# A three-mixer decoder block on 8 cores: wb2's products behind av's, wb1 and wb0 by column halves in turn, and two more ring slots in the K/V units

## The chip, the cores and the metric

The kernel runs on one Trainium2 chip, as one program on 8 cores. Each core produces 64 of the 512 output rows. The metric is the device time of the slowest core in microseconds (us), the median of several runs.

## The reference

The block computes, in float32, a pre-normed hidden state, one wide input projection, three causal token mixers, a sigmoid-gated merge of their projections, and an output projection on the residual:

```python
h = rms_norm(x, norm_g)
aq, ak, av, ag, bq, bkv, bbg, bg, cu, cg, mg = split(h @ w_in)
oa = diff_attention(qa, ka, va, lam)             # A: two softmax maps per head, 4 heads
oa = rms_norm(oa, a_subln_g) * (1 - lam_init)    # oa[q] needs all 4 heads' P @ V
ya = (oa * silu(ag)) @ w_branch[0]
ob = nsa_attention(...)                          # B: compressed, selected and window attention
yb = (ob * silu(bg)) @ w_branch[1]
oc = pool_mixer(cu, c_w, c_scale)                # C: trailing means of 2, 4, 8, 16 positions
yc = (oc * silu(cg)) @ w_branch[2]
g = sigmoid(mg.reshape(S, 3, D))
merged = g[:, 0] * ya + g[:, 1] * yb + g[:, 2] * yc
out = x + merged @ w_out                         # D = 1024, S = 512, branch width 512
```

## The kernel before

Every core computes the keys and values of all 512 positions (chunks sw, cmp and ak) and everything else for its own 64 rows. Five engines run five programs that wait for one another on semaphores. The order on each engine is written out by hand in the string `SCHEDULE`: each engine walks through its steps and does its part of each, so the order of the steps that an engine shares is its program order.

**Weights.** 43 pieces of 1 MB come from memory in the order of `STREAM`, all from SyncE's queue (SP) at L455, into `ring`, which has `NSLOT` = 7 slots. Piece n goes into the slot that piece n-7 held, and SP waits until that piece is used; its queue is in order, so a waiting load holds up the later ones. `xn` (x with positions on the partitions, two loads of 1 MB) and `xr` come by ScalarE's queue (L599, L600).

**K/V units.** The keys and values need more accuracy than one pass gives, so their weights are split into a high and a low part, in `kv_hi` and `kv_lo` (4 units of 512 columns each). The last to use them is the step `kv ak 7`.

**The stages around the change.** Names of steps, in TensorE's order:
- `sc h`, `mx h`, `ps h`, `pt h` are scores, maximum and exponential, scaling, and transposed fold of the map of head h of mixer A. PE's part of `sc` is L1075 to L1190, DVE's of `ps` L899 and L900, PE's of `pt` L1205 (products with `fold`). `Pr` has two halves, used in turn.
- `own mg2.i` (L1067) is a fourth of the projection for the merge gate of mixer C; the stages before it run such pieces between steps that wait for another engine.
- `wx k` (L1235), k = 0 to 7, is the attention map times x (mixer A's values are not formed: the map meets x first, and the weight `av` after it). `wxd k` (L603) is ScalarE's copy of its result into `PHT`.
- `own av.i` (L1030) is PHT times the weight av, for two of the four heads; it needs both weight pieces. Behind it come `oas` (squares on ACT L615, sum on DVE, power on POOL) and `oan` (DVE L911, L914), the norm and gate of mixer A, then `otr` (PE L1083, transposes) and `otd` (ACT L701), which give `oA`.
- `own wb2.i` and `own wb1.i` (L1035) are mixers C and B (`oC`, `oBg`) times their branch weights, 512 columns at a time, two of the four row blocks of the contraction per piece. `own wb0.i` (L1043) is mixer A (`oA`) times its weight, by halves: piece i makes half of the columns over all four row blocks, and needs both weight pieces.
- `merge 2`, `merge 1` (DVE L957, L960) and `merge0 h` (L965, L968) multiply the products by the gates and add them up in `acc`.
- `mtr h` (PE L1083, ACT L730) transposes a half of `acc` into `mT`. `own wo.i` is the output projection: wo.0 and wo.1 (L1050) need only mtr 0, wo.2 and wo.3 (L1061) need mtr 1 and the last weight piece. `final h` (DVE L975) adds the residual, and two queues store the result.

`TAIL_BANK` and `ALTERNATING` say which PSUM bank a product goes to: wb1, wb0 and wo have banks of their own once the wx results are copied, all the others alternate between banks 4 and 5, and wait for the last but one.

Of the kernel before, what the change touches and what calls it, by code (L numbers as in the profile page):

```python
# [48 lines left out]
def hybrid_trunk(nc, xh, swh, xs_a, xs_b, wst, misc_in, late_in, xr_in, xn_in, out):  # L49
# [78 lines left out]
    with ctx:  # L128
        def sem(name):
            return ctx.enter_context(nc.semaphore(name))  # L130
# [603 lines left out]
        def _(dve):  # L734
# [5 lines left out]
            for step in steps:  # L740
# [237 lines left out]
        def _(pe):  # L978
# [9 lines left out]
            def own_piece(name):  # L988
                c, i = chunk_of(name), int(name.split(".")[1])
                w = ring[:, slot_of(name), :]  # L990
# [30 lines left out]
                elif c == "av":  # L1021

                    wait_loaded(pe, "av.1")
                    pe.wait_ge(wx_drained, NK)
# [6 lines left out]
                elif c in ("wb1", "wb2"):  # L1031
                    for k in range(2 * i, 2 * i + 2):
                        for n in range(2):
                            o = (k % 2) * D + n * BW
# [310 lines left out]
```

## Time and profile before

| | us |
|---|---|
| median of 3 runs | 206.71 (206.03 to 208.11) |
| the profiled execution, its own time | 205.29 |
| its span on the slowest core (core 4 of 8; the others 201.6 to 203.5) | 203.7 |
| TensorE busy within the span | 192.4 (94%) |
| VectorE, ScalarE, GpSimd busy | 80.3, 68.7, 33.2 |

The span runs from the first to the last instruction on the slowest core; the execution's own time holds 1.6 us more around it. The granted TensorE clock of the profiled cores is 0.990 to 1.000 of full speed. All stages named below are those of core 4. Most of PE's time is gapless, so the time is read from where it waits.

### The profile page before, as it was taken

Reading aid. Unit: us, or ns where it says so; the run is one execution under the profiler, and the core shown is the slowest. Engines: PE = TensorE matmul, PEld = TensorE weight load, DVE = VectorE, ACT = ScalarE, POOL = GpSimd, SP = SyncE. Lnnn points to the kernel's source line nnn. Section 1 sums busy time; section 2 is a strip of 40 time slices with the busy share of each in tenths; the row PEclk is TensorE's granted clock in tenths of the full one; section 3 lists DMA queues with packets and bytes.
Section 4 is the critical chain, followed back from the end, with each engine's and each line's share of the span. In section 5 each row is a group of like instructions: output and inputs, shape, how many; then the busy total and the mean of one; then the engine's idle time right before and its main releaser. Section 6 shows DMA issues by size and latency. Waiting matters only on the chain.

```text
span 203.7 us, 3542 instructions; the slowest of 8 cores (201.6 to 203.7 us)
## 1 busy us (share of the span) xinstructions
PE 192.4 (94%) x1138; PEld 127.9 (63%) x1138; DVE 80.3 (39%) x167; ACT 68.7 (34%) x145; POOL 33.2 (16%) x53
## 2 busy tenths in 40 slices
PE   7999779899999999999999999999999999987893
PEld 7788558665678656564766755454746486872661
DVE  0557656267655756252222020464365101004301
ACT  3457801484134452430322354423523012211000
POOL 6100662562200040000000016143000000001000
PEclk9999996999999999999999999999999999999999
DMA  6999999999999509903999997999999994305942
GB/s 139 265 319 331 351 330 344 323 341 348 338 346 338 214 0 264 333 24 132 245 306 343 333 370 282 283 338 312 354 346 310 299 343 134 156 3 187 267 167 52
DMA packets 8258, 53.51 MB, mean 263 GB/s; under 512 B 944, under 2 KB 1200, under 8 KB 2224
## 3 DMA queue, kind: packets, MB, share of 16 engines
q1 hardware_dynamic: 7504, 50.39, 75.0%
q10 hardware_dynamic: 736, 2.88, 4.7%
q8 instruction: 10, 0.16, 0.3%
q14 instruction: 8, 0.07, 0.1%
HBM read 53.01 MB, written 0.26 MB: 262 GB/s over the span
## 4 chain that ended last, share of the span: by engine, by line
PE 80%; DMA 11%; SPq 2%; issue 2%; ACT 2%; DVE 1%; POOL 0%; DVEq 0%; ACTq 0%; POOLq 0%
DMA ring<-wst 11%; PE PS L1067 11%; PE PS L1075 8%; PE PS L1011 8%; PE PS L1077 8%; PE PS L1076 8%; PE PS L1235 7%; PE PS L1083 4%; PE PS L1016 4%; PE PS L1020 3%; PE PS L1205 2%; PE PS L1050 2%; PE PS L1218 2%; PE PS L1035 2%; PE PS L1030 2%
## 5 line engine op out<-in xcount | busy, mean ns | idle before, releaser
L1067 PE MATMUL PS<-ring,ho 128*64 128x512 f32 x96 | 22.9, 602 | 0.0
L1011 PE MATMUL PS<-ring,ho 128*64 128x256 f32 x160 | 19.0, 384 | 3.2 <-DMA ring<-wst 2.6
L481 POOL TENSOR_SCALAR st<-st 128x4 f32<-128x4 f32 (+3 forms) x12 | 3.2, 267 | 110.5 <-DVE st L806 63.1
L1075 PE MATMUL PS<-kv_hi,hT_hi 128*128 128x512 f32 x48 | 20.7, 431 | 0.0
L1076 PE MATMUL PS<-kv_lo,hT_hi 128*128 128x512 f32 x48 | 19.4, 405 | 0.0
L1077 PE MATMUL PS<-kv_hi,hT_lo 128*128 128x512 f32 x48 | 19.4, 404 | 0.0
L669 ACT ACTIVATE Pr<-PS,st 128x512 f32<-128x512 f32 x12 | 8.2, 687 | 29.3 <-DVE st L890 19.9
L1011 PEld LDWEIGHTS PS<-ring,ho 128*64 128x64 f32 x160 | 11.4, 137 | 10.0 <-issue 5.9
L1235 PE MATMUL PS<-WT,xn_sb 128*128 128x256 f32 x64 | 14.3, 382 | 0.0
L482 POOL TENSOR_TENSOR st<-st,half_pow 128x4 f32<-128x4 f32 (+3 forms) x12 | 14.0, 1168 | 1.8
L1235 PEld LDWEIGHTS PS<-WT,xn_sb 128*128 128x128 f32 x64 | 12.0, 190 | 3.2 <-issue 1.6
L890 DVE TENSOR_REDUCE st<-PS 128x1 f32<-128x512 f32 x12 | 8.3, 689 | 12.7 <-PE PS L1190 12.3
L738 DVE TENSOR_TENSOR kv_lo<-ring,kv_hi 128x512 fp32r<-128x512 f32 x12 | 8.1, 689 | 11.2 <-ACT kv_hi L562 11.1
L1067 PEld LDWEIGHTS PS<-ring,ho 128*64 128x64 f32 x96 | 6.1, 136 | 9.4 <-issue 8.9
L1077 PEld LDWEIGHTS PS<-kv_hi,hT_lo 128*128 128x128 f32 x48 | 9.3, 194 | 2.4
L1076 PEld LDWEIGHTS PS<-kv_lo,hT_hi 128*128 128x128 f32 x48 | 9.5, 197 | 2.0
L1075 PEld LDWEIGHTS PS<-kv_hi,hT_hi 128*128 128x128 f32 x48 | 9.5, 198 | 1.9
L744 DVE SCALAR_TENSOR_TENSOR hT_lo<-head,hT_hi 128x512 fp32r<-128x512 f32 x8 | 6.0, 750 | 10.8 <-ACT hT_hi L552 10.8
L603 ACT ACTIVATE PHT<-PS,head 128x256 f32<-128x256 f32 x8 | 3.8, 473 | 18.5 <-PE PS L1235 18.5
L806 DVE TENSOR_REDUCE st<-sqk 128x4 f32<-128x256 f32 (+1 forms) x10 | 5.2, 522 | 8.8 <-ACT sqk L595 8.7
L552 ACT ACTIVATE hT_hi<-head 128x512 fp32r<-128x512 f32 x8 | 5.7, 718 | 7.6 <-DMA head<-xs_b 3.1
L562 ACT ACTIVATE kv_hi<-ring 128x512 fp32r<-128x512 f32 x12 | 7.3, 624 | 2.5 <-PE PS L1077 2.4
(232 smaller groups left out, 323.6 us busy)
## 6 DMA issues: line engine op xcount, KB each, us to landing
ring<-wst SPq DMA_DIRECT2D x43, 1024.0 KB, 11.5
head<-xs_b SPq DMA_DIRECT2D x2, 1024.0 KB, 12.5
xn_sb<-xn ACTq DMA_DIRECT2D x2, 1024.0 KB, 15.1
head<-xs_a SPq DMA_DIRECT2D x3, 512.0 KB, 7.4
misc_sb<-misc SPq DMA_DIRECT2D x1, 928.0 KB, 16.1
late_sb<-late ACTq DMA_DIRECT2D x1, 384.0 KB, 9.4
head<-xh SPq DMA_DIRECT2D x1, 280.0 KB, 3.4
head<-swh SPq DMA_DIRECT2D x1, 256.0 KB, 3.9
```

Of the source, the lines that this page charges most:

```text
L482: return pool.tensor_tensor(dst, dst, half_pow[0:dst.shape[0], :].broadcast_to(list(dst.shape)), ALU.pow)
L669: act.activation(Pr[:, n % 2, :], map_bank(a), ACT.Exp, bias=negmax[:, n % 2:n % 2 + 1], accum_out=rowsum[:, n % 2:n % 2 + 1]).then_inc(ex ...
L738: return dve.tensor_tensor(dst, src, hi.bitcast(F32), ALU.subtract)
L890: dve.tensor_reduce(negmax[:, n % 2:n % 2 + 1], map_bank(a), AX.X, ALU.max, negate=True).then_inc(maxed, 1)
L1011: ins = pe.matmul(bank[rows_(m), 0:HB], ho[:, k, HALO:QH], w[:, o:o + HB], start=k == 0, stop=k == NK - 1)
L1016: ins = pe.matmul(bank[rows_(m), 0:HID], X[:, l, m, :], w[:, o:o + HID], start=l == 0, stop=l == LP - 1)
L1067: ins = pe.matmul(bank[rows_(n), :], ho[:, k, HALO:QH], w[:, o:o + BW], start=k == 0, stop=k == NK - 1)
L1075: pe.matmul(o, s[0], m[0], start=start, stop=False)
L1076: pe.matmul(o, s[0], m[1], start=False, stop=False)
L1077: return pe.matmul(o, s[1], m[0], start=False, stop=stop)
L1083: ins = pe.transpose(tr_bank[0:v.shape[1], i * n:(i + 1) * n], v, ident[0:n, 0:n])
L1235: ins = pe.matmul(wx_bank(a), xn[:, t, a * P:(a + 1) * P], WT[:, t, :, :].rearrange("p h q -> p (h q)"), start=t == 0, stop=t == NT - 1)
```

## The change

It moves steps in `SCHEDULE` and pieces in `STREAM`, splits wb1 by column halves as wb0 is, and gives the ring two more slots. No product is added or left out.
- wb2.0 (between pt 1 and pt 2) and wb2.1 (between wx 2 and wx 3) go behind av.1. `merge 2` follows oan on DVE.
- The order behind them is otr, wb1.0, wb0.0, wb1.1, mtr 0, wb0.1, wo.0, mtr 1, wo.1, wo.2, wo.3. Before it was wb1.0, wb1.1, otr, wb0.0, wb0.1, mtr 0, wo.0. Here wb1.i and wb0.i are column halves i, and `merge1 h` works on one half as `merge0 h` does.
- av's products wait for the copies of wx one by one (`wx_drained` k + 1) in place of all 8 ahead of the first.
- `more` lies in the memory of kv_hi and kv_lo and holds two pieces. mg2.3 and av.0 are loaded into it once all K/V products are made (`KV_ALL`); from av.1 on a piece is loaded behind the one 9 earlier in the stream.

```diff
 STREAM = """...
-    mg1.1 mg1.2 mg1.3 cu.0 cu.1 mg2.0 mg2.1 wb2.0 mg2.2 mg2.3 wb2.1 av.0 av.1 wb1.0 wb1.1 wb0.0 wb0.1 wo.0 wo.1 wo.2 wo.3""".split()
+    mg1.1 mg1.2 mg1.3 cu.0 cu.1 mg2.0 mg2.1 mg2.2 mg2.3 av.0 av.1 wb2.0 wb2.1 wb1.0 wb0.0 wb1.1 wb0.1 wo.0 wo.1 wo.2 wo.3""".split()
 ITEM = 2048
+FIRST_MORE = "mg2.3"
...
 SCHEDULE = """
...
-    final 0, final 1, own wo.2, own wo.3
+    own wo.0, mtr 1, own wo.1, own wo.2, final 0, own wo.3, final 1
...
-    NSLOT, NUNIT = 7, 4
+    NSLOT, NMORE, NUNIT = 7, 2, 4
...
-        kv_hi, kv_lo = sb("kv_hi", [P, NUNIT, UNIT], F32R), sb("kv_lo", [P, NUNIT, UNIT], F32R)
+
+        early = ExitStack()
+        kv_hi, kv_lo = sb("kv_hi", [P, NUNIT, UNIT], F32R, early), sb("kv_lo", [P, NUNIT, UNIT], F32R, early)
+        early.close()
+        more = sb("more", [P, NMORE, ITEM], F32)
...
+        slots, behind, loads = [], [], []
+        for n in range(len(STREAM)):
+            m = n - STREAM.index(FIRST_MORE)
+            behind.append(None if n < 2 or 0 <= m < NMORE else n - NSLOT - (NMORE if m >= 0 else 0))
+            slots.append(NSLOT + m if 0 <= m < NMORE else n if n < NSLOT else slots[behind[n]])
+            loads.append(len([1 for i in range(2, n + 1) if slots[i] == slots[n]]))
+
         def slot_of(name):
-            return STREAM.index(name) % NSLOT
+            return slots[STREAM.index(name)]
...
         def half_bank(c, h):
 
-            return (own_bank(c) if h == 0 else PS[:, B_OWN + (0 if c == "wb0" else 1), :])[:, 0:HB]
+            return (own_bank(c) if h == 0 else PS[:, {"wb1": 2, "wb0": B_OWN, "wo": B_OWN + 1}[c], :])[:, 0:HB]
...
-                if NSLOT <= n < NSLOT + 2:
+                if n >= NSLOT and behind[n] is None:
+
+                    sp.wait_ge(kv_made, KV_ALL)
+                elif NSLOT <= n < NSLOT + 2:
...
                 elif n >= NSLOT:
-                    was = STREAM[n - NSLOT]
+                    was = STREAM[behind[n]]
...
-                    elif c == "av":
-
-                        wait_own(sp, "av.1")
+                    elif c in ("av", "wb1"):
+
+                        wait_own(sp, f"{c}.1")
                     else:
                         wait_own(sp, was)
-                sp.dma_start(ring[:, n % NSLOT, :], wst[n - 2]).then_inc(ring_in[n % NSLOT], 16)
+                sp.dma_start(slot_view(slots[n]), wst[n - 2]).then_inc(ring_in[slots[n]], 16)
...
-                    if a == 1:
-                        link(dve.tensor_tensor(acc[:, :], acc[:, :], y_[:, :], ALU.add))
-                elif kind == "merge0":
+                elif kind in ("merge1", "merge0"):
+                    b = int(kind[5])
                     h = slice(a * HB, (a + 1) * HB)
-                    wait_own(dve, f"wb0.{a}")
-                    dve.wait_ge(mg_done, MGS.index("mg0") + 1)
-                    link(dve.scalar_tensor_tensor(y_[:, h], S[0][:, h], 1.0, half_bank("wb0", a), ALU.add, ALU.mult))
+                    wait_own(dve, f"wb{b}.{a}")
+                    dve.wait_ge(mg_done, MGS.index(f"mg{b}") + 1)
+                    link(dve.scalar_tensor_tensor(y_[:, h], S[b][:, h], 1.0, half_bank(f"wb{b}", a), ALU.add, ALU.mult))
...
-                    pe.wait_ge(wx_drained, NK)
                     for k in range(NK):
-                        wk = ring[:, slot_of(f"av.{k // 4}"), :]
+                        pe.wait_ge(wx_drained, k + 1)
+                        wk = slot_view(slot_of(f"av.{k // 4}"))
...
-                elif c == "wb0":
-
-                    wait_loaded(pe, "wb0.1")
+                elif c in ("wb0", "wb1"):
+
+                    wait_loaded(pe, f"{c}.{1 - i}")
                     for k in range(4):
-                        wk = ring[:, slot_of(f"wb0.{k // 2}"), :]
+                        wk = slot_view(slot_of(f"{c}.{k // 2}"))
                         for n in range(2):
                             o = (k % 2) * D + n * BW + i * HB
-                            ins = pe.matmul(half_bank(c, i)[rows_(n), :], oA[:, k, :], wk[:, o:o + HB], start=k == 0, stop=k == 3)
+                            ins = pe.matmul(half_bank(c, i)[rows_(n), :], oT[int(c[2])][:, k, :], wk[:, o:o + HB], start=k == 0, stop=k == 3)
```

In `SCHEDULE` the end of the text now reads, from oas on: "oas, oan, own wb2.0, own wb2.1, otr, otd, merge 2, own wb1.0, own wb0.0, merge1 0, merge0 0, own wb1.1, mtr 0, merge1 1, own wb0.1, merge0 1, own wo.0, mtr 1, own wo.1, own wo.2, final 0, own wo.3, final 1".

How it moves instructions, with three places shown.

TensorE from pt 1 to the last wx before (L1205 is pt, L1035 with oC is wb2, L1067 is mg2, L1235 is wx):

```order
L1205 MATMUL PS<-fold,Pr 128x64 x4
L1035 MATMUL PS<-ring,oC 64x512 x4
L1205 MATMUL PS<-fold,Pr 128x64 x4
L1067 MATMUL PS<-ring,ho 64x512 x4
L1205 MATMUL PS<-fold,Pr 128x64 x4
L1067 MATMUL PS<-ring,ho 64x512 x4
L1235 MATMUL PS<-WT,xn_sb 128x256 x12
L1035 MATMUL PS<-ring,oC 64x512 x4
```

and in the changed kernel (L1225 is pt, L1087 mg2, L1255 wx):

```order
L1225 MATMUL PS<-fold,Pr 128x64 x8
L1087 MATMUL PS<-ring,ho 64x512 x4
L1225 MATMUL PS<-fold,Pr 128x64 x4
L1087 MATMUL PS<-more,ho 64x512 x4
L1255 MATMUL PS<-WT,xn_sb 128x256 x32
```

pt 2 now follows pt 1 at once, and nothing stands between wx 2 and wx 3.

TensorE from av to wo.3 before (L1030 av, L1035 with oBg wb1, L1083 with zag otr, L1043 wb0, L1083 with acc mtr, L1050 and L1061 wo):

```order
L1030 MATMUL PS<-ring,PHT 64x128 x32
L1035 MATMUL PS<-ring,oBg 64x512 x8
L1083 MATMUL PS<-ident,zag 128x128 x2
L1043 MATMUL PS<-ring,oA 64x256 x16
L1083 MATMUL PS<-ident,acc 128x128 x2
L1050 MATMUL PS<-ring,mT 64x256 x8
L1083 MATMUL PS<-ident,acc 128x128 x2
L1050 MATMUL PS<-ring,mT 64x256 x8
L1061 MATMUL PS<-ring,mT 64x256 x16
```

and in the changed kernel from behind av on (L1055 is wb2, L1063 the halves of wb1 with oBg and of wb0 with oA):

```order
L1055 MATMUL PS<-ring,oC 64x512 x8
L1103 MATMUL PS<-ident,zag 128x128 x2
L1063 MATMUL PS<-ring,oBg 64x256 x8
L1063 MATMUL PS<-ring,oA 64x256 x8
L1063 MATMUL PS<-ring,oBg 64x256 x8
L1103 MATMUL PS<-ident,acc 128x128 x2
L1063 MATMUL PS<-ring,oA 64x256 x8
L1070 MATMUL PS<-more,mT 64x256 x8
L1103 MATMUL PS<-ident,acc 128x128 x2
L1070 MATMUL PS<-more,mT 64x256 x8
L1081 MATMUL PS<-ring,mT 64x256 x16
```

wb2 stands where wb1 stood, wb1 is cut in two and laid around wb0.0, and mtr 0 has wb0.1 behind it in place of wo.0.

VectorE before, from merge 2 (L957 into acc) to the end:

```order
L957 SCALAR_TENSOR_TENSOR acc<-S,PS 128x512
L905 TENSOR_REDUCE st<-sqk 128x2
L911 TENSOR_TENSOR y_<-PS,st 128x256
L914 TENSOR_TENSOR zag<-zag,y_ 128x256
L957 SCALAR_TENSOR_TENSOR y_<-S,PS 128x512
L960 TENSOR_TENSOR acc<-acc,y_ 128x512
L965 SCALAR_TENSOR_TENSOR y_<-S,PS 128x256
L968 TENSOR_TENSOR acc<-acc,y_ 128x256
L965 SCALAR_TENSOR_TENSOR y_<-S,PS 128x256
L968 TENSOR_TENSOR acc<-acc,y_ 128x256
L975 TENSOR_TENSOR acc<-PS,xr_sb 128x256 x2
```

and in the changed kernel (L926 to L935 are oas and oan, L977 merge 2, L984 and L987 the half merges):

```order
L926 TENSOR_REDUCE st<-sqk 128x2
L932 TENSOR_TENSOR y_<-PS,st 128x256
L935 TENSOR_TENSOR zag<-zag,y_ 128x256
L977 SCALAR_TENSOR_TENSOR acc<-S,PS 128x512
L984 SCALAR_TENSOR_TENSOR y_<-S,PS 128x256
L987 TENSOR_TENSOR acc<-acc,y_ 128x256
L984 SCALAR_TENSOR_TENSOR y_<-S,PS 128x256
L987 TENSOR_TENSOR acc<-acc,y_ 128x256
L984 SCALAR_TENSOR_TENSOR y_<-S,PS 128x256
L987 TENSOR_TENSOR acc<-acc,y_ 128x256
L984 SCALAR_TENSOR_TENSOR y_<-S,PS 128x256
L987 TENSOR_TENSOR acc<-acc,y_ 128x256
```

merge 2 comes behind oan, and merge 1's two whole instructions have become four halves, one of each merge in turn with those of merge0.

## Rows read from the trace of the kernel before

**Rows 1.** Page: the span, and TensorE's busy time.
```profile
span 203.7 us, 3542 instructions; the slowest of 8 cores (201.6 to 203.7 us)
PE 192.4 (94%) x1138; PEld 127.9 (63%) x1138; DVE 80.3 (39%) x167; ACT 68.7 (34%) x145; POOL 33.2 (16%) x53
```

**Rows 2.** Timeline of PE, 154 to 204: start, length, line, operands, count, [idle before].
```profile
154.75 1.94 PE L1035 MATMUL PS<-ring,oC 128*64 128x512 f32 x8
156.62 1.10 PE L1205 MATMUL PS<-fold,Pr 128*128 128x64 f32 x8
162.43 5.45 PE L1235 MATMUL PS<-WT,xn_sb 128*128 128x256 f32 x24
167.80 1.94 PE L1035 MATMUL PS<-ring,oC 128*64 128x512 f32 x8
169.67 8.90 PE L1235 MATMUL PS<-WT,xn_sb 128*128 128x256 f32 x40
179.29 3.71 PE L1030 MATMUL PS<-ring,PHT 128*64 128x128 f32 x64 [0.72 <-ACT PHT L603]
182.80 3.63 PE L1035 MATMUL PS<-ring,oBg 128*64 128x512 f32 x16
186.91 0.41 PE L1083 MATMUL PS<-ident,zag 128*128 128x128 f32 x2 [0.48 <-DVEq L915]
188.11 3.67 PE L1043 MATMUL PS<-ring,oA 128*64 128x256 f32 x32 [0.79 <-ACT oA L701]
191.71 0.44 PE L1083 MATMUL PS<-ident,acc 128*128 128x128 f32 x2
192.78 1.95 PE L1050 MATMUL PS<-ring,mT 128*64 128x256 f32 x16 [0.62 <-ACT mT L730]
194.65 0.44 PE L1083 MATMUL PS<-ident,acc 128*128 128x128 f32 x2
196.80 3.62 PE L1061 MATMUL PS<-ring,mT 128*64 128x256 f32 x32
```

**Rows 3.** Timeline, DVE, the scaling that the third A transpose waits for.
```profile
154.25 0.55 DVE L900 TENSOR_SCALAR Pr<-Pr,st 128x512 f32<-128x512 f32 x1
```

**Rows 4.** Timeline, DVE and ACT between PE's last stages, 186 to 193.
```profile
186.13 0.42 DVE L914 TENSOR_TENSOR zag<-zag,y_ 128x256 f32<-128x256 f32 x1 [0.20 <-DVE y_ L911]
186.96 0.69 DVE L957 SCALAR_TENSOR_TENSOR y_<-S,PS 128x512 f32<-128x512 f32 x1 [0.40 <-DVE zag L914]
187.47 0.38 ACT L701 ACTIVATE oA<-PS 128x256 f32<-128x256 f32 x1 [3.94 <-PE PS L1083]
190.23 0.42 DVE L965 SCALAR_TENSOR_TENSOR y_<-S,PS 128x256 f32<-128x256 f32 x1 [1.70 <-PE PS L1043]
190.76 0.42 DVE L968 TENSOR_TENSOR acc<-acc,y_ 128x256 f32<-128x256 f32 x1
192.25 0.38 ACT L730 ACTIVATE mT<-PS 128x256 f32<-128x256 f32 x1 [4.39 <-PE PS L1083]
```

**Rows 5.** Timeline of SP's queue, the issues of wo.1 to wo.3: start, length.
```profile
183.08 0.80 SPq L455 DMA_DIRECT2D ring<-wst  x2
184.79 0.33 SPq L455 DMA_DIRECT2D ring<-wst  x1
```

**Rows 6.** DMA issues, 184 to 186: wo.3 alone, KB, us to landing.
```profile
ring<-wst SPq DMA_DIRECT2D x1, 1024.0 KB, 11.6
```

**Rows 7.** Timelines of SP's and ACT's queues: the loads of wb2.0, and of xn.
```profile
124.91 0.33 SPq L455 DMA_DIRECT2D ring<-wst  x1
132.48 0.99 ACTq L599 DMA_DIRECT2D xn_sb<-xn  x2
```

**Rows 8.** Tile xn_sb: landing times of its two loads, us after issue.
```profile
DMA to landing us min/median/max: 12.1/15.1/18.1
```

**Rows 9.** Windows: length, busy PE, PEld, DVE, ACT, POOL, PEclk, DMA share, GB/s.
```profile
122.00:126.00 4.00, 4.00 (x26) 2.05 (x22) 0.43 (x1) 1.46 (x4) 3.30 (x3) 1.00 0.68 266
130.00:134.00 4.00, 4.00 (x32) 2.64 (x29) 2.35 (x5) 1.50 (x4) 1.48 (x2) 1.00 1.00 344
```

More of the change, by code:

```diff
@@ L38 @@
     ktr ak 3, drain cu, cpt, ktd ak 3, pool, drain pool, pv 2, gtr cg, drain pv2, cw, sc 0, mx 0, sc 1, mx 1, drain cw, sc 2, own mg2.0, ps 0,
-    own mg2.1, pt 0, mx 2, ps 1, ptd 0, sc 3, pt 1, ps 2, mx 3, own wb2.0, pt 2, own mg2.2, ps 3, ptd 1, pt 3, ptd 2, own mg2.3, ptd 3, wx 0,
-    wxd 0, wx 1, wxd 1, wx 2, own wb2.1, wxd 2, wx 3, drain mg2, wx 4, wx 5, wxd 3, wx 6, wxd 4, wx 7, wxd 5, wxd 6, wxd 7, merge 2, own av.0,
-    own av.1, own wb1.0, oas, own wb1.1, oan, otr, otd, merge 1, own wb0.0, merge0 0, own wb0.1, mtr 0, merge0 1, own wo.0, mtr 1, own wo.1,
-    final 0, final 1, own wo.2, own wo.3
+    own mg2.1, pt 0, mx 2, ps 1, ptd 0, sc 3, pt 1, ps 2, mx 3, pt 2, own mg2.2, ps 3, ptd 1, pt 3, ptd 2, own mg2.3, ptd 3, wx 0, wxd 0,
+    wx 1, wxd 1, wx 2, wxd 2, wx 3, drain mg2, wx 4, wx 5, wxd 3, wx 6, wxd 4, wx 7, wxd 5, wxd 6, wxd 7, own av.0, own av.1, oas, oan,
+    own wb2.0, own wb2.1, otr, otd, merge 2, own wb1.0, own wb0.0, merge1 0, merge0 0, own wb1.1, mtr 0, merge1 1, own wb0.1, merge0 1,
+    own wo.0, mtr 1, own wo.1, own wo.2, final 0, own wo.3, final 1
 """
@@ L107, in drains_dve @@
                 yield f"wb{s[1]}"
-            elif s[0] == "merge0" and s[1] == 1:
-                yield "wb0"
+            elif s[0] in ("merge0", "merge1") and s[1] == 1:
+                yield f"wb{s[0][5]}"
     DVE_DRAINED = list(drains_dve())
@@ L245, in hybrid_trunk @@
         swh_in = sem("swh_in")
-        ring_in = [sem(f"ring_in{i}") for i in range(NSLOT)]
+        ring_in = [sem(f"ring_in{i}") for i in range(NSLOT + NMORE)]
         misc_done, late_done, xr_done, stored = sem("misc_done"), sem("late_done"), sem("xr_done"), sem("stored")
@@ L275, in linker, with slot_view @@
             return link
-        def slot_of(name):
-            return STREAM.index(name) % NSLOT
+        slots, behind, loads = [], [], []
[4 more added lines that the diff above has]
+            loads.append(len([1 for i in range(2, n + 1) if slots[i] == slots[n]]))
+        def slot_of(name):
+            return slots[STREAM.index(name)]
+        def slot_view(i):
+            if i < NSLOT:
+                return ring[:, i, :]
+            return more[:, i - NSLOT, :]
         def wait_loaded(eng, name):
             n = STREAM.index(name)
-            eng.wait_ge(ring_in[n % NSLOT], 16 * (n // NSLOT + (0 if n % NSLOT < 2 else 1)))
+            eng.wait_ge(ring_in[slots[n]], 16 * loads[n])
         def wait_own(eng, name):
@@ L334, in raw_of @@
             name = f"{c}.{k // per}"
-            return name, ring[:, slot_of(name), (k % per) * UNIT:(k % per + 1) * UNIT]
+            return name, slot_view(slot_of(name))[:, (k % per) * UNIT:(k % per + 1) * UNIT]
         def unit(c, k):
@@ L968, in _ @@
                     link(dve.tensor_tensor(acc[:, h], acc[:, h], y_[:, h], ALU.add))
-                    dve.sem_inc(merged, 1)
+                    if b == 0:
+                        dve.sem_inc(merged, 1)
                 elif kind == "final":
@@ L989, in own_piece @@
                 c, i = chunk_of(name), int(name.split(".")[1])
-                w = ring[:, slot_of(name), :]
+                w = slot_view(slot_of(name))
                 bank = own_bank(c)
@@ L1030, in own_piece @@
                             ins = pe.matmul(bank[rows_(m), i * P:(i + 1) * P], PHT[:, k, h, :], wk[:, o:o + P], start=k == 0, stop=k == NK - 1)
-                elif c in ("wb1", "wb2"):
+                elif c == "wb2":
                     for k in range(2 * i, 2 * i + 2):
@@ L1056, in own_piece @@
                     for j in (2, 3):
-                        wk = ring[:, slot_of(f"wo.{j}"), :]
+                        wk = slot_view(slot_of(f"wo.{j}"))
                         for kk in range(2):
```

9 lines of the change are left out of this document (4 added, 5 removed).

## The prediction

> **What bounds the kernel now.** I read the page first: PE is busy 192.4 of 203.7 us [rows 1], so the time is the sum of PE's work and the few places where it waits. Then PE's timeline over the last quarter, where all moved steps lie. The reader should look there at two things: from 154.75 to the end of wx one step starts where the last ends, and behind wx the brackets name four stretches in which PE stands still [rows 2]. They are 0.72 us before av (the copy of the last wx result), 0.48 before otr (the norm of mixer A), 0.79 before wb0 (ACT's copy of oA) and 0.62 before wo.0 (ACT's copy of mT), 2.61 us in all. No load stops PE in this stretch, but one is close: wo.3 was issued at 184.79 and took 11.6 us [rows 5, 6], so it landed at 196.39, and the products that need it began at 196.80 [rows 2]. That is a margin of 0.41 us, which matters for a change that wants PE there sooner.
>
> **wb2.0 and wb2.1 leave their places.** Each took 1.87 us (154.75 to 156.62, 167.80 to 169.67) [rows 2]. The second stood between two wx steps that wait for nothing recent, so wx closes up by 1.87. The first covered a wait. pt 2 needs DVE's scaling of the third map, which ended at 154.25 + 0.55 = 154.80 [rows 3], and PE is now there at 154.75. What a result of another engine takes to start PE is bounded by two rows: the mT copy ended at 192.63 and PE went on at 192.78 (0.15) [rows 2, 4]; the gate product ended at 186.55 and otr began at 186.91 (0.36) [rows 2, 4]. The scaling signals directly, without the second instruction that oan has, so I take 0.2: pt 2 begins at 155.0, a new gap of 0.25 (0.2 to 0.4). pt 3's scaling was done long before: mg2.2 (some 1.87 like its kind) still stands between pt 2 and pt 3. So wx begins at 162.43 - 1.62 = 160.8 and ends at 178.57 - 1.62 - 1.87 = 175.08 (178.57 is av's start less its 0.72).
>
> **av waits copy by copy.** The last copy comes 0.72 after the end of wx, but the products of k = 7 are the last eighth of av.0. av took 182.80 - 179.29 = 3.51 [rows 2], so they come 7/8 of 1.76 = 1.54 us after av's start. The 0.72 is gone: **-0.72**. The price is a wait on 15 more groups of products. Below zero it can't go, since an added wait frees nothing. The near row for nothing is wx, whose eight steps each carry such a wait: 24 instructions took 167.80 - 162.43 = 5.37, the same 0.22 each as within a step. The upper bound is what a change of step costs elsewhere: a wb2 piece alone took 1.87, half of wb1's unbroken 3.63 is 1.82 [rows 2], so 0.055 each and 0.8 in all. The waits are met long before, so I lean to wx's row: **+0.1**. Nothing else is queued behind them that another engine wants sooner.
>
> **wb2 behind av.** It takes wb1's place as the cover of the norm chain: wb1 was 3.63 and otr began 7.62 after av's start (186.91 - 179.29). wb2 has the same shape and count, so the 0.48 before otr stays, and otr comes at 175.08 + 7.62 + 0.1 = 182.8. Two pieces of 1.87 in a row should take 3.63 like wb1, so **-0.11**. On DVE merge 2 now follows oan as merge 1 did; it is done at about 186.96 + 0.69 - 4.1 = 183.55 [rows 4], and the first to wait for it is wb0.0, at 185.0.
>
> **wb1 and wb0 by halves.** otr's 0.38 ends at 183.2. Then wb1.0 runs while ACT copies oA. Before, wb0 could begin 1.20 after otr's start, so oA is there at 184.0, and wb0.0 comes only after a half of wb1, 3.67 / 2 = 1.83 later, at 185.0. **-0.79**. Then wb1.1 to 188.7 and mtr 0. mtr 0 needs merge0 0: in the trace DVE started on a half 0.29 after it was made (188.11 + 1.83 = 189.94, then 190.23), ended the second instruction at 191.18, and with 0.36 to PE that is 1.60 behind the end of the half [rows 2, 4]. wb0.0 ends at 186.85, so mtr 0 may begin at 188.45, and wb1.1 ends at 188.7: covered, by 0.25. mtr 0's copy took 1.07 to wo.0 (191.71 to 192.78); wb0.1 now lies over it for 1.83: **-0.62**. mtr 1 needs merge0 1 at 190.9 + 1.60 = 192.5, and wo.0 lasts to 192.8. wo itself keeps its order.
>
> Halving wb1 costs what the same columns cost wb0: 3.67 against 3.63, **+0.04** [rows 2]. That row also speaks on a rule. The Trainium skill (Perfetto Trace Analysis, Optimizing Tensor Performance) says that larger matmuls are more efficient than smaller ones where possible, which speaks against this half of the change; by the rows its price is 0.04 us, not the 0.79 that the split covers.
>
> **Loads.** SP's queue issues mg2.2 where wb2.0 was issued, at 124.91 [rows 7]; mg2.3 and av.0 go right after it, their slots being free since kv ak 7, which lies ahead of mg1.0 in PE's order, while the issue at 124.91 waited for mg1.1. All pieces to wo.0 come no later than before. At the end wo.1 and wo.2 still wait for av.1 and wo.3 waits for wb2.0 in the place of wb1.0; all that is earlier by 4.1 us, so wo.3 is issued at 180.7 and lands at 192.3. Its products are due at 194.9. The margin grows from 0.41 to 2.6 us, since only PE's wb2 work, not the load, was moved behind the issue. The other queue is ACT's: xn was issued at 132.48 with landing times up to 18.1 us [rows 7, 8], to about 151, and wx needs it at 160.8. By 132.5 SP has now issued two pieces more. If they all stood in one line ahead of xn, 2 MB at 344 GB/s [rows 9] is 6.1 us: 157.0, still 3.8 ahead. ACT's and POOL's own orders keep their sequence.
>
> In a sentence apart: the Trainium skill (DMA: Bandwidth & Descriptors, Queues, rings and completion order) says that each DMA engine takes packets from the queues in turn, by which a longer line on SP's queue would not delay xn at all (151, not 157).
>
> **The sum.** -0.72 - 0.79 - 0.62 + 0.25 + 0.1 - 0.11 + 0.04 = -1.85 us. Read by start times: wo.0 at 190.9 in place of 192.78. The profiled execution has 205.29 us with a span of 203.7 [rows 1]; it would be 203.4 with a span of 201.85. The median of the runs stood 1.42 above that execution, and I take the same 1.85 off it: 206.71 - 1.85 = 204.86, say 204.8.
>
> **The rivals.**
> *The covers are too thin.* Two new covers have 0.25 and 0.3 us to spare, and DVE has two instructions more in that stretch, all linked. If each half merge took 0.3 longer to answer, PE would lose some 0.1 to 0.5 at mtr 0 and mtr 1; with av's waits at their upper 0.8 and pt 2's gap at 0.4 the gain falls to 0.5 or so. For it: nothing in the trace shows such dense waits in av, where a product takes only 55 ns. Against: the lags are measured on the same instructions. 205.3 to 206.3, taken as 205.7.
> *The load margin counted.* The unprofiled runs are 0.7 to 2.8 us over the profiled one, and in that one wo.3 had 0.41 us to spare. If in the others it came late by a microsecond, PE waited there, and the change takes that too: 206.71 - 1.85 - 1.0 = 203.9. For it: the thin margin. Against: no profiled core shows such a wait, and the loads that end the first stage could spread the runs just as well.
> *xn comes late, and it gets slower.* One mechanism: the deeper line on SP's queue starves ACT's queue between 125 and 160, and wx 0 waits. It decides from a landing at 160.8; it eats the whole gain at 162.7, and makes the kernel 1% slower (208.8) at 164.7, 13.7 us later than now. For it: the DMA engines are busy all through 130 to 134 [rows 9]. Against: 13.7 us at 344 GB/s are 4.7 MB, and 2 MB are added, part of them in time that was free (the engines were 0.68 busy from 122 to 126 [rows 9]). I give it 0.04, as 208.
> *The change is not what it says.* The two slots bring nothing in themselves, as no load stopped PE before; if wb2's place were all that counts, the gain without the halves would be 0.72 - 0.25 - 0.1 + 0.11 = 0.5, 206.2. But the order of PE shows the halves in their new places, so I give it no chance of its own.
>
> **How the numbers follow.** The forecast, -1.4 to -2.3, has 0.57; thin covers 0.21; the load margin 0.18; xn late 0.04. A measurement of this kernel can tell about 1% (2.07 us) from no change. The forecast lies just inside that: of its 0.57 I put 0.23 beyond 1%, and all of the load case, 0.41; slower has the 0.04 and a little for what I can't see, 0.05; the rest, 0.54, is within. The range runs from the load case, 203.7, to the upper end of thin covers, 206.3, with about 1 in 10 left out.
>
> **What the profile will show.** Right: no wait of PE before av; 0.4 to 0.5 before otr; none before the first product with oA and before wo.0; wb2.0 and wb2.1 gone from before wx; a small gap before pt 2; wo.3's landing over 2 us before its use; wx ending near 175.1 if the first 150 us are unchanged. Wrong: av over 3.8 us (its waits cost); a gap before mtr 0 or mtr 1 put down to DVE (thin covers); wx waiting for xn; or a first stage that differs by more than all this.

## The result and the profile after

| | before | changed |
|---|---|---|
| median of 6 runs, us | 206.34 (205.68 to 208.11) | 203.65 (202.77 to 204.53) |
| profiled execution, its own time, us | 205.29 | 202.77 |
| its span on the slowest core, us | 203.7 | 201.2 |

The ratio is 0.9865, with a 95% interval of 0.9817 to 0.9913: some 2.7 us less. The forecast was 204.8, 1.85 us less than before. The direction held and the size did not; 203.65 lies just under the range's low end of 203.7.

The changed kernel's page shows the same busy time of PE in a shorter span, so by the page all that went is time in which PE stood (before: [rows 1]); the starts below say more than that:

```profile
span 201.2 us, 3595 instructions; the slowest of 8 cores (199.7 to 201.2 us)
PE 192.4 (96%) x1154; PEld 129.5 (64%) x1154; DVE 81.3 (40%) x169; ACT 68.7 (34%) x145; POOL 32.5 (16%) x53
```

PE's timeline of the changed kernel, core 6, answers to [rows 2] (start, length, line, operands, count, [idle before]). L1225 is pt, L1087 mg2, L1255 wx, L1050 av, L1055 wb2, L1103 otr and mtr, L1063 the halves of wb1 (oBg) and wb0 (oA), L1070 and L1081 wo:

```profile
153.93 2.20 PE L1225 MATMUL PS<-fold,Pr 128*128 128x64 f32 x16
156.06 1.94 PE L1087 MATMUL PS<-ring,ho 128*64 128x512 f32 x8
...
160.83 14.08 PE L1255 MATMUL PS<-WT,xn_sb 128*128 128x256 f32 x64
174.84 1.09 PE L1050 MATMUL PS<-more,PHT 128*64 128x128 f32 x16
...
178.39 3.60 PE L1055 MATMUL PS<-ring,oC 128*64 128x512 f32 x16
182.48 0.41 PE L1103 MATMUL PS<-ident,zag 128*128 128x128 f32 x2 [0.49 <-DVEq L936]
182.93 1.95 PE L1063 MATMUL PS<-ring,oBg 128*64 128x256 f32 x16
184.67 1.93 PE L1063 MATMUL PS<-ring,oA 128*64 128x256 f32 x16
186.40 1.93 PE L1063 MATMUL PS<-ring,oBg 128*64 128x256 f32 x16
188.26 0.44 PE L1103 MATMUL PS<-ident,acc 128*128 128x128 f32 x2
188.62 1.95 PE L1063 MATMUL PS<-ring,oA 128*64 128x256 f32 x16
190.40 1.90 PE L1070 MATMUL PS<-more,mT 128*64 128x256 f32 x16
...
194.38 3.62 PE L1081 MATMUL PS<-ring,mT 128*64 128x256 f32 x32
```

Two things are to be seen. Of the four brackets only that before otr is left (0.49). And the steps between are shorter than the prediction made them. Its own steps, measured start to start, so that no modelled end enters:

| stretch | before | changed | difference | predicted |
|---|---|---|---|---|
| pt 1 to wx 0 | 8.61 | 6.90 | -1.71 | -1.62 |
| wx 0 to av | 16.86 | 14.01 | -2.85 | -2.59 |
| av | 3.51 | 3.55 | +0.04 | +0.10 |
| wb2 (before: wb1) to otr | 4.11 | 4.09 | -0.02 | 0 |
| otr to wo.0 (changed: with wb1 in it) | 5.87 | 7.92 | +2.05 | +2.26 |
| wo.0 to wo.2 | 4.02 | 3.98 | -0.04 | 0 |
| sum | | | -2.53 | -1.85 |

From mg2.0's start (148.32, and 148.42 in the changed kernel) to wo.2's start that is 48.48 against 45.96 us. The start of mg2.0 is 0.1 later, and the tail behind wo.2 is the same, so the whole 2.5 us of the span lie in these rows. It is no accident of one core: the same stretch is 48.47 to 48.50 us on all eight cores before and 45.94 to 45.96 on all eight of the changed kernel. The +2.26 is the prediction's own: -0.79 and -0.62, and 3.67 for wb1. The difference to the forecast, 0.68, lies in the second row (0.26), the fifth (0.21) and in small pieces. The medians differ by 2.69; the 0.16 beyond the trace is well within the interval.

### The profile page after: what moved, and what is told of

Its sections match the earlier page's. It is cut to its first block, busy times and chain, and to the rows that moved or that the text cites. A ratio compares the mean times of both kernels' runs of the same rounds, so it can differ in the third digit from the quotient of the medians.

```text
span 201.2 us, 3595 instructions; the slowest of 8 cores (199.7 to 201.2 us)
## 1 busy us (share of the span) xinstructions
PE 192.4 (96%) x1154; PEld 129.5 (64%) x1154; DVE 81.3 (40%) x169; ACT 68.7 (34%) x145; POOL 32.5 (16%) x53
## 4 chain that ended last, share of the span: by engine, by line
PE 80%; DMA 11%; SPq 2%; issue 2%; ACT 1%; DVE 1%; POOL 0%; DVEq 0%; ACTq 0%; POOLq 0%
PE PS L1087 11%; DMA ring<-wst 11%; PE PS L1031 8%; PE PS L1095 8%; PE PS L1097 8%; PE PS L1096 8%; PE PS L1255 7%; PE PS L1103 4%; PE PS L1063 4%; PE PS L1036 4%; PE PS L1040 3%; PE PS L1225 2%; PE PS L1238 2%; PE PS L1050 2%; PE PS L1070 2%; PE PS L1081 2%
## 5 line engine op out<-in xcount | busy, mean ns | idle before, releaser
L1087 PE MATMUL PS<-ring,ho 128*64 128x512 f32 x88 | 21.0, 601 | 0.0
L1031 PEld LDWEIGHTS PS<-ring,ho 128*64 128x64 f32 x160 | 11.4, 136 | 9.2 <-issue 5.1
L1255 PE MATMUL PS<-WT,xn_sb 128*128 128x256 f32 x64 | 14.1, 381 | 0.0
L1255 PEld LDWEIGHTS PS<-WT,xn_sb 128*128 128x128 f32 x64 | 12.1, 190 | 2.4 <-issue 0.8
L911 DVE TENSOR_REDUCE st<-PS 128x1 f32<-128x512 f32 x12 | 8.3, 689 | 12.7 <-PE PS L1210 12.3
L1087 PEld LDWEIGHTS PS<-ring,ho 128*64 128x64 f32 x88 | 5.6, 136 | 8.7 <-issue 8.3
L926 DVE TENSOR_REDUCE st<-sqk 128x2 f32<-128x256 f32 x1 | 0.4, 420 | 19.7 <-ACT sqk L636 19.7
```

What stands on the lines that cost most here:

```text
L911: dve.tensor_reduce(negmax[:, n % 2:n % 2 + 1], map_bank(a), AX.X, ALU.max, negate=True).then_inc(maxed, 1)
L1031: ins = pe.matmul(bank[rows_(m), 0:HB], ho[:, k, HALO:QH], w[:, o:o + HB], start=k == 0, stop=k == NK - 1)
L1087: ins = pe.matmul(bank[rows_(n), :], ho[:, k, HALO:QH], w[:, o:o + BW], start=k == 0, stop=k == NK - 1)
L1255: ins = pe.matmul(wx_bank(a), xn[:, t, a * P:(a + 1) * P], WT[:, t, :, :].rearrange("p h q -> p (h q)"), start=t == 0, stop=t == NT - 1)
```

## The experiments

All kernels were timed or profiled beside the kernel before. "Stage" is the stretch from mg2.0's start to wo.2's start. Four of them (wb2.1 moved alone, mtr 0, half of wb1.0, mg2.2) have one profiled execution and no timing; they are read by the trace alone, where the stage of one kernel agrees within 0.02 us on all eight cores (wb2.1 moved alone: on six, and two cores began wo.2 0.15 later).

**Av's wait undone.** Is 0.98, what the stretch from wx to av lost beyond wb2.1's 1.87, all av's wait?

```diff
-                        pe.wait_ge(wx_drained, k + 1)
+                        pe.wait_ge(wx_drained, NK)
```

> The changed kernel with one part undone: av waits for all eight copies of wx ahead of its first product. Theory B (a removed wait gives back its bracket, as the prediction had it): from wx's first product to av's first 14.01 + 0.72 = 14.73 us, and the kernel loses 0.72. Theory R (a removed wait gives back its bracket and the run-in, since in an unbroken stream the next step starts before the modelled end of the last): 14.01 + 0.98 = 14.99, and av itself 3.51 in place of 3.55. If it is 14.73, the other 0.26 of that stretch came from wx closing up over wb2.1's place. Whole time: 0.989 to 0.991 of the kernel before by either.

PE's timeline, wx, av and wb2:

```profile
161.22 14.08 PE L1255 MATMUL PS<-WT,xn_sb 128*128 128x256 f32 x64
176.01 1.09 PE L1050 MATMUL PS<-more,PHT 128*64 128x128 f32 x16 [0.72 <-ACT PHT L624]
...
179.53 3.63 PE L1055 MATMUL PS<-ring,oC 128*64 128x512 f32 x16
```

wx to av is 176.01 - 161.22 = 14.79, so the wait costs 0.78, its bracket and 0.06. My theory of a run-in of 0.26 fell: the other 0.20 went with the place of wb2.1. av took 3.52, so the fifteen added waits cost 0.03. The time was 0.9921 of before (0.9886 to 0.9957), with the expected 0.989 to 0.991 inside the interval.

**The same part done alone**, in the kernel before.

```diff
-                    pe.wait_ge(wx_drained, NK)
                     for k in range(NK):
+                        pe.wait_ge(wx_drained, k + 1)
```

> The kernel before with one part done alone: av waits for the copies of wx one by one. Theory B: 0.72 less 0.04 for the added waits, from mg2.0's start to wo.2's start 48.48 - 0.68 = 47.80 us, 0.9967 of before. Theory R: 48.48 - 0.94 = 47.54, 0.9954 of before.

```profile
162.54 5.45 PE L1235 MATMUL PS<-WT,xn_sb 128*128 128x256 f32 x24
...
178.61 3.71 PE L1030 MATMUL PS<-ring,PHT 128*64 128x128 f32 x64
```

wx, with wb2.1 in it, to av is 16.07 against 16.86: 0.79. The stage went from 48.48 to 196.13 - 148.42 = 47.71, 0.77 less. Both directions agree at 0.78, nearer to the bracket than to my 0.98. Timed it was 0.9972 (0.9947 to 0.9998).

**wb2.1 moved out of wx, and nothing else**, in the kernel before.

```diff
-    ... own mg2.3, ptd 3, wx 0, wxd 0, wx 1, wxd 1, wx 2, own wb2.1, wxd 2, ...
+    ... own mg2.3, ptd 3, own wb2.1, wx 0, wxd 0, wx 1, wxd 1, wx 2, wxd 2, ...
```

> The kernel before with one move alone: wb2.1 from between wx 2 and wx 3 to ahead of wx 0. No wait is touched. Theory K (a change from one kind of product to another costs PE about 0.1 us, so an interruption of wx costs more than wb2.1's own 1.87): from mg2.3's start to av's start shorter by 0.1 to 0.2 us; wx in one piece takes 14.0 to its modelled end plus the 0.78 of av's wait. Rival: nothing, the 0.2 that the changed kernel gained there came from elsewhere.

mg2.3, wb2.1, wx and av:

```profile
161.68 1.94 PE L1067 MATMUL PS<-ring,ho 128*64 128x512 f32 x8
163.45 1.89 PE L1035 MATMUL PS<-ring,oC 128*64 128x512 f32 x8
165.26 14.08 PE L1235 MATMUL PS<-WT,xn_sb 128*128 128x256 f32 x64
180.06 3.71 PE L1030 MATMUL PS<-ring,PHT 128*64 128x128 f32 x64 [0.72 <-ACT PHT L603]
```

No wait was touched, and PE needed less for the same products. From wb2.1's start to av's it is 16.61, where wx with wb2.1 inside took 16.86 [rows 2]; mg2.3 took 1.77 in place of the 1.87 of a piece that stands alone. Together 0.35, more than the 0.1 to 0.2 expected. wx in one piece takes 14.80, as in the kernel with av's wait undone. The kind of product changes two times fewer in this order, so a change costs PE some 0.1 to 0.2 us here, and an interruption of wx costs 1.87 and some 0.2. By "kind" I mean the weights in the rows, `128*128` for wx and `128*64` for mg2, wb2 and av: mg2.3 and wb2.1 are of one kind. What in the change costs, no run shows. This profile's own time (205.98) is no verdict: its mg2.0 began at 149.44, 1.1 late, and its core had a granted clock of 0.71 from 144 to 146 us and 0.50 from 146 to 148, ahead of the stretch that is read here.

**mtr 0 behind wb0.1 again**, in the changed kernel.

```diff
-    own wb1.1, mtr 0, merge1 1, own wb0.1, merge0 1,
+    own wb1.1, merge1 1, own wb0.1, mtr 0, merge0 1,
```

> The changed kernel with mtr 0 put behind wb0.1 again, so that wo.0 waits for ACT's copy of mT. Undoing av's wait showed what such a wait costs: 0.78 us for a bracket of 0.72. Theory: bracket 0.62 plus some 0.07, so from otr's start to wo.0's start 7.92 + 0.69 = 8.61 us. Rival (the run-in is 0.2 or more here, because more than the brackets came back in the tail): 8.75 or above.

otr, mtr 0 and wo.0:

```profile
181.75 0.41 PE L1103 MATMUL PS<-ident,zag 128*128 128x128 f32 x2 [0.49 <-DVEq L936]
...
189.25 0.44 PE L1103 MATMUL PS<-ident,acc 128*128 128x128 f32 x2
190.32 1.95 PE L1070 MATMUL PS<-more,mT 128*64 128x256 f32 x16 [0.62 <-ACT mT L751]
```

otr to wo.0 is 8.57, so mtr 0's place is worth 0.65: bracket 0.62 and 0.03. The cover for oA can be read too: from otr's start to the next product it took 1.20 before (186.91 to 188.11 [rows 2]) and takes 0.45 now (182.48 to 182.93), 0.75 for a bracket of 0.79. That leaves 7.92 - 5.87 + 0.65 + 0.75 = 3.45 us for wb1's two halves, less than the 3.67 that the prediction took. In the changed kernel a half stands 1.74 and 1.73 behind the last (182.93, 184.67, 186.40), 3.47 for a pair; the prediction took 1.83 from the busy time of a run that began from standstill.

**Two slots given to the kernel before, in its own order.** Did unprofiled runs wait for wo.3, whose margin was 0.41?

```diff
+FIRST_MORE = "mg2.3"
...
-    NSLOT, NUNIT = 7, 4
+    NSLOT, NMORE, NUNIT = 7, 2, 4
...
-                    was = STREAM[n - NSLOT]
+                    was = STREAM[behind[n]]
```

> The kernel before, its order untouched, with two more slots in the memory of the K/V units: wo.0 to wo.2 are loaded before av ends, wo.3 right behind av.1, so wo.3 lands about 5 us earlier and its margin grows from 0.41 to 5 us or more. Theory L (in runs without a profile wo.3 came late, and the change took that wait too): 0.5 to 1.5 us faster, 0.993 to 0.998 of before. Theory R or B: PE's timeline is as before, and the time too, 1.000 within 0.002.

The load of wo.3 alone (KB, us to landing), issued at 183.20:

```profile
ring<-wst SPq DMA_DIRECT2D x1, 1024.0 KB, 5.5
```

It landed at 188.7 in place of 196.4, due at 196.9, and the time was 1.0013 of before (0.9989 to 1.0037). The rival that the load margin counted is excluded: eight us of margin are worth nothing.

**The changed order on seven slots.**

```diff
-            behind.append(None if n < 2 or 0 <= m < NMORE else n - NSLOT - (NMORE if m >= 0 else 0))
-            slots.append(NSLOT + m if 0 <= m < NMORE else n if n < NSLOT else slots[behind[n]])
+            behind.append(None if n < 2 else n - NSLOT)
+            slots.append(n % NSLOT)
```

> The changed order with the ring's seven slots alone, nothing in the memory of the K/V units. The prediction said that the slots bring nothing in themselves. By that theory PE's timeline stays as in the changed kernel, 0.9865 of before. The rival says that wb2 behind av needs them: wb0.1 and wo.0 are issued only after av.1 (178.4), wo.3 only after wb1.1 (188.3); a load needs at least 5.9 us, so wb0.0, due at 184.7, waits some 0.5 to 2 us for wb0.1, and wo.2, due at 194.4, waits 1 to 3 us for wo.3. In all 1.5 to 4 us given back: 0.993 to 1.005 of before.

The time was 1.0224 of before (1.0184 to 1.0263), worse than either theory. On core 1, the slowest, SP's issue of wo.3 and its landing time:

```profile
188.24 0.33 SPq L476 DMA_DIRECT2D ring<-wst  x1
```

```profile
ring<-wst SPq DMA_DIRECT2D x1, 1024.0 KB, 10.7
```

PE's last step there, and below it the same step of core 4 and of core 0:

```profile
199.04 5.88 PE L1081 MATMUL PS<-ring,mT 128*64 128x256 f32 x32 [4.66 <-DMA ring<-wst]
```

```profile
194.04 3.67 PE L1081 MATMUL PS<-ring,mT 128*64 128x256 f32 x32 [1.66 <-DMA ring<-wst]
```

```profile
194.99 5.22 PE L1081 MATMUL PS<-ring,mT 128*64 128x256 f32 x32 [2.44 <-DMA ring<-wst]
```

188.24 + 10.7 = 198.94, and PE went on at 199.04 after 4.66 us. I had the wait's size at 1 to 3 us; it was 1.7 to 4.7. The wait of wb0.0 for wb0.1 came on four cores, 0.36 to 0.84 us. What I hadn't at all is the 5.88 us of the last 32 products, which take 3.62 in the changed kernel. The windows of core 1 show it (length, busy PE, PEld, DVE, ACT, POOL, granted clock, DMA share, GB/s):

```profile
194.00:196.00 2.00, 0.38 (x4) 0.00 (x0) 0.00 (x0) 0.00 (x0) 0.00 (x0) 1.00 0.99 410
196.00:198.00 2.00, 0.00 (x0) 0.00 (x0) 0.00 (x0) 0.00 (x0) 0.00 (x0) 0.68 0.49 197
...
200.00:202.00 2.00, 2.00 (x12) 1.24 (x10) 0.00 (x0) 0.00 (x0) 0.00 (x0) 0.50 0.00 0
```

The granted clock went from 1.00 through 0.68 to 0.50, from 2.4 to 1.2 GHz, while PE stood, and stayed there for most of the products behind. On core 0 it fell about when the products began again: 0.69 from 194 to 196 us, 0.50 from 196 to 198. All five cores that waited 2.44 to 4.66 us needed 5.22 to 5.88 for these products; the three that waited 1.66, 1.95 and 2.21 needed 3.67. So the two slots are worth 3.6% in this order, a part of it by the clock, and nothing in the old one.

**One slot more than seven.**

```diff
-    NSLOT, NMORE, NUNIT = 7, 2, 4
+    NSLOT, NMORE, NUNIT = 7, 1, 4
...
-        more = sb("more", [P, NMORE, ITEM], F32)
+        more = sb("more", [P, 2, ITEM], F32)
```

> The changed kernel with one slot more than seven in place of two. The last piece, wo.3, is then issued when wb2.1 is used (182.0), 1.7 us later than with two slots and 6 earlier than with none. With seven, wo.3 came 1.7 to 4.7 us late. Theory (the time goes by when the last load is issued): wo.3 lands 182.0 + 11.6 = 193.6, due at 194.4: no wait or one below 1 us, 0.986 to 0.992 of before. Rival: the queue of four loads behind av.1 sets the landing, not the issue of the last one: 1 to 3 us of wait as with seven, 1.00 or more.

wo.2's start, and wo.3's load, issued at 182.00:

```profile
194.93 3.67 PE L1081 MATMUL PS<-ring,mT 128*64 128x256 f32 x32 [0.46 <-DMA ring<-wst]
```

```profile
ring<-wst SPq DMA_DIRECT2D x1, 1024.0 KB, 12.8
```

182.00 + 12.8 = 194.8, against a use at about 194.3: 0.46 us of wait here, 1.00 on core 4, 0.79 on core 2, 0.66 on core 7 and none on the other four. The time was 0.9921 (0.9894 to 0.9949), above the changed kernel's 0.9866. So the time goes by when the last piece is issued. It landed 10.7 to 13.1 us behind its issue here, and I took 11.6. That distance is no constant: with seven slots it was 7.7 to 10.7 us, and 5.5 where no other piece was on its way.

**Half of wb1.0 ahead of otr**, in the changed kernel.

```diff
-    own wb2.0, own wb2.1, otr, otd, merge 2, own wb1.0, ...
+    own wb2.0, own wb2.1, pre wb1.0, otr, otd, merge 2, own wb1.0, ...
...
+                if kind == "pre":
+                    own_piece(a, (0, 1))
+                elif kind == "own":
+                    own_piece(a, (2, 3) if a == "wb1.0" else range(4))
```

> The changed kernel with the first two of the four row blocks of wb1.0 ahead of otr and the other two behind it. That fills the 0.49 us before otr. The second half, 0.9 us, and otr's 0.37 must cover the 1.20 that oA takes, which leaves 0.07. Theory: no bracket before otr, from av's start to wo.0's start 15.56 - 0.49 - 0.07 + 0.08 for the added change of product kind = 15.1 us. Rival (the cover behind otr is too thin): a new bracket of 0.1 to 0.4 before the first product with oA, and 15.2 to 15.5.

```profile
174.50 1.09 PE L1050 MATMUL PS<-more,PHT 128*64 128x128 f32 x16
...
178.05 3.60 PE L1055 MATMUL PS<-ring,oC 128*64 128x512 f32 x16
181.48 1.03 PE L1063 MATMUL PS<-ring,oBg 128*64 128x256 f32 x8
182.44 0.44 PE L1104 MATMUL PS<-ident,zag 128*128 128x128 f32 x2
182.81 1.08 PE L1063 MATMUL PS<-ring,oBg 128*64 128x256 f32 x8
183.72 1.90 PE L1063 MATMUL PS<-ring,oA 128*64 128x256 f32 x16
...
189.42 1.90 PE L1070 MATMUL PS<-more,mT 128*64 128x256 f32 x16
```

No bracket is left, on either side of otr. av to wo.0 is 14.92 against 15.56: 0.64 for a bracket of 0.49, more than the 0.46 expected. The 0.08 that I added for a change of kind is not there: the products of wb2 and wb1 are of one kind (`128*64`) and differ only in their columns, and wb2's two pieces run into wb1.0 in 3.43 us (178.05 to 181.48), 0.17 less than their busy time.

**mg2.2 between pt 1 and pt 2**, in the changed kernel.

```diff
-    ... pt 1, ps 2, mx 3, pt 2, own mg2.2, ps 3, ptd 1, pt 3, ...
+    ... pt 1, ps 2, mx 3, own mg2.2, pt 2, ps 3, ptd 1, pt 3, ...
```

> The changed kernel with mg2.2 between pt 1 and pt 2, and pt 3 right behind pt 2. The wait for the third map's scaling is covered again, and pt 3's scaling is some 0.5 us old by then. Theory: from pt 1's start to wx's start 6.90 - 0.16 = 6.74 us, less another 0.1 as one change of product kind goes. Rival: pt 3 now waits for its own scaling, 6.9 or more.

```profile
153.47 1.00 PE L1225 MATMUL PS<-fold,Pr 128*128 128x64 f32 x8
...
156.26 2.00 PE L1225 MATMUL PS<-fold,Pr 128*128 128x64 f32 x16
...
160.06 14.08 PE L1255 MATMUL PS<-WT,xn_sb 128*128 128x256 f32 x64
```

pt 1 to wx is 6.59 against 6.90: 0.31, for a wait that shows no bracket at all. It was hidden in the row of 16 products in 2.20 us, where here 16 take 2.00 and their starts 1.93. I had expected 0.16 for the wait and 0.1 for one change of kind fewer. But both orders change kind equally often between pt 1 and wx, so the 0.31 is the wait's alone.

**The changed kernel again, and three covers at once.** The third cover is before the pooling products (lines of `SCHEDULE` joined):

```diff
-    own cu.0, ktr ak 2, ks ak 3, cps, own cu.1, kn ak 3, drain pv1, ktd ak 2, ktr ak 3, drain cu, cpt, ktd ak 3,
+    own cu.0, ks ak 3, cps, own cu.1, kn ak 3, drain pv1, drain cu, ktr ak 2, ktd ak 2, ktr ak 3, cpt, ktd ak 3,
```

> The changed kernel once more, beside the two below. By its trace, 2.5 us less than the kernel before: 0.9878. If something outside the tail had helped its first runs (0.9865), it would not repeat.

> The changed kernel with three more waits covered: half of wb1.0 ahead of otr (0.64 us less in its own trace), mg2.2 between pt 1 and pt 2 (0.32 less), and ktr ak 2 moved behind cu.1, with ScalarE's copy of U ahead of that of ktr ak 2, to cover the 0.48 that PE waits for U ahead of the pooling products. Theory: the three add up, from mg2.0's start to wo.2's start 45.0 us, no bracket ahead of the pooling products, 0.64 + 0.32 + 0.5 = 1.5 us less than the changed kernel, 0.980 to 0.982 of before. Rival: ScalarE is now late with the copies that sc 0 needs, and a wait before sc 0 takes the 0.5 back: 0.983 of before.

The changed kernel came to 0.9866 (0.9829 to 0.9903), 202.61 us: the first result repeats. With three covers it was 0.9831 (0.9796 to 0.9867), 201.82 us: 0.8 less, where 1.5 was expected. The stage is 45.01, as the two single traces add up to. The third cover gave nothing. Its PE rows (the step behind the pooling products, mg2.0, wo.2), and ACT's:

```profile
143.29 0.65 PE L1246 MATMUL PS<-T 128*64 128x256 f32 x4 [0.29 <-ACT T L708]
...
148.16 3.65 PE L1087 MATMUL PS<-ring,ho 128*64 128x512 f32 x16
...
193.17 3.62 PE L1081 MATMUL PS<-ring,mT 128*64 128x256 f32 x32
```

```profile
141.00 0.68 ACT L680 ACTIVATE U<-PS,st 80x512 f32<-80x512 f32 x1 [5.22 <-PE PS L1040]
...
141.58 0.58 ACT L642 ACTIVATE KA_hi<-PS 128x512 fp32r<-128x512 f32 x1
...
142.06 1.09 ACT L708 ACTIVATE T<-PS 32x128 f32<-32x128 f32 x4
```

and PE in the changed kernel's second trace:

```profile
141.97 1.08 PE L1263 MATMUL PS<-late_sb,U 80*128 80x64 f32 x8 [0.48 <-ACT U L680]
...
147.75 3.65 PE L1087 MATMUL PS<-ring,ho 128*64 128x512 f32 x16
```

The 0.48 for U is gone, and 0.29 came for ScalarE's copy of the compressed map (L708), which now stands behind the copies of U and of KA_hi. cu.0's start to mg2.0's start is 14.34 (133.82 to 148.16) against 14.33 (133.42 to 147.75). Up to the pooling products the new order gains 0.44 (8.11 against 8.55 from cu.0's start), and the steps behind them, up to sc 0, lose it again, 0.36 of it before pv 2. So the wait that I feared before sc 0 came three steps earlier. This version is faster than the kernel before. Against the changed kernel its stage is 0.93 shorter (45.01 against 45.94), by the two other covers; the 0.8 between the medians is hardly clear of the noise, and the intervals overlap.

## Why the prediction missed

The waits went and stayed where the prediction had them; what failed is the size of terms, nearly all in the same direction: the change gained more than it allowed. The step that failed most is the closing up of wx, and next to it the price of wb1's halves.

- **-0.72 for av's wait:** 0.78 by two experiments. The part was right, the bracket is a little short of the price.
- **wb2.1's 1.87:** 2.07. "wx closes up by 1.87" left out that the interruption itself costs, 0.20 here by the kernel with av's wait undone, and 0.25 with wb2.1 moved alone, where no wait changed. A stretch of wx that is broken costs more than its products: in one piece it takes 14.80 with av's wait behind it, and 16.86 with wb2.1 inside, 2.06 more for a piece of 1.87.
- **+0.25 at pt 2:** net 0.16 (1.87 less 1.71). The wait itself is worth 0.31, more than the 0.25 that was forecast and within its 0.2 to 0.4; the other 0.15 came back as at wx, since wb2.0 no longer parts pt 1 from pt 2.
- **+0.1 for the waits in av:** 0.03 to 0.04. The near row (wx) was the right one, the upper bound of 0.8 far off.
- **-0.79 and -0.62:** mtr 0's place is worth 0.65, the cover for oA 0.75. But wb1's halves were given 1.83 each, from 3.67 / 2, a busy time with a modelled end, where [rows 2] show 3.60 from start to start, and a run without a standing start has 1.73 each. wb1 took 3.45 in place of 3.67, which is the 0.21 of this row.
- **-0.11 for two pieces of wb2 in a row:** held. wb2 to otr takes 4.09, wb1 to otr took 4.11.
- **+0.04 for halving wb1:** right. Two halves take 3.47 in the unbroken run, two whole pieces that run into products of the same kind 3.43 (with half of wb1.0 ahead of otr). By the rule of the Trainium skill (Perfetto Trace Analysis, Optimizing Tensor Performance) larger matmuls are better where possible; the trace agrees, with 0.04 us.
- **The 0.48 before otr stays:** 0.49. Filling it gave 0.64.
- **Thin covers:** the rival did not come in. DVE ended the half that mtr 0 needs at 187.72 (the row below), and with the 0.36 to PE that is 188.08, against mtr 0 at 188.26. A margin of 0.18 was enough.

```profile
187.30 0.42 DVE L987 TENSOR_TENSOR acc<-acc,y_ 128x256 f32<-128x256 f32 x1
```

- **The loads:** wo.3 was issued at 180.36 and took 11.4 us, to 191.76, due at 194.38: 2.6 us of margin, as predicted. "The two slots bring nothing in themselves" is true of the old order (1.0013) and misleading for the new one, which loses 3.6% without them. The prediction never worked out what the order would be without the slots.

```profile
180.36 0.33 SPq L476 DMA_DIRECT2D ring<-wst  x1
```

```profile
ring<-wst SPq DMA_DIRECT2D x1, 1024.0 KB, 11.4
```

- **xn:** its loads landed 12.2 and 18.3 us after issue, against 12.1 and 18.1 [rows 8], though two pieces more stood on SP's queue. By the rule of the Trainium skill (DMA: Bandwidth & Descriptors, Queues, rings and completion order), that each DMA engine takes packets from its queues in turn, this is what should be; the trace agrees. A single line would have given 6.1 us more. The line was longer indeed: SP's two loads issued at 130 and about 132 us landed 22.6 and 23.7 us after issue, in place of 8.3 and 12.7.

```profile
DMA to landing us min/median/max: 12.2/15.2/18.3
```

- **The load margin:** excluded by the nine slots in the old order. So the time near this rival's 203.9 came by another way than the one it named. What it was to explain, the spread of the runs, goes with the clock: in two later groups of the kernel before (25 and 14 executions) the four whose slowest core had a mean granted clock of 0.982 or 0.983 took 206.09 to 206.56 us, nearly all the others less.
- **The base:** the median of before was 206.34 over six runs, not 206.71. That is 0.37 of the miss in absolute time, and none of the miss in the difference. In the two later groups it was 205.23 and 205.38, so the absolute forecast stood on a base that moves by more than a microsecond; the ratio, 0.9865 and 0.9866, does not.

Beside wx (0.26) and wb1 (0.21), 0.21 remain: 0.09 at pt 2, 0.06 for the waits in av, and 0.06 before otr and in wo, which no experiment takes apart.

## What to carry to other kernels

When a full engine's steps are moved, measure them from start to start and look at their neighbours: leaving a run of equal products and coming back cost 0.2 to 0.25 us here beyond the moved work itself, and three waits gave back 0.03 to 0.15 more than their brackets, one 0.04 less. Ask of each buffer that a change adds what the new order would do without it; here the gain of 1.3% stands on two slots whose absence makes it a loss of 2.2%.

## What the runs showed of the hardware that I had not expected

- A wait at the very end can be paid twice: with 4.66 us of standing the granted clock went from 1.00 to 0.50, and 32 products took 5.88 us in place of 3.62. After 2.44 us on another core they took 5.22, after 1.66 to 2.21 on three others 3.67.
- The cores differ by such a stretch before the stage begins: on the slowest core of the kernel before (core 4) the granted clock is 0.61 and 0.54 in the windows from 32 to 36 us and mg2.0 begins at 148.32; on core 0 it is 1.00 throughout and mg2.0 begins at 146.39.
- PE's cost for a change from one kind of product to another: with wb2.1 moved out of the middle of wx to behind mg2.3, the same products and waits took 0.35 us less, for two changes fewer.
- A wait can hide inside a merged row: 16 products in 2.20 us carried one that cost 0.31 us and had no bracket.
